# A hybrid mixer and expert layer: expert 2's weights fetched into another buffer, two gate steps and one matrix build moved

**Profile.** One profiled execution on the slowest core, in us unless ns is written; L12 is line 12 of the kernel. 1 busy time (PEld: TensorE's weight loads), 2 busy tenths in 40 slices (PEclk: granted clock), 3 DMA queues, 4 the chain that ended last, 5 costly groups with the idle time before them and its releaser, 6 DMA issues.

```text
span 789.8 us, 10566 instructions
## 1 busy us (share of the span) xinstructions
PE 695.0 (88%) x3642; PEld 509.3 (64%) x3642; DVE 474.3 (60%) x800; ACT 350.6 (44%) x523; POOL 306.6 (39%) x407
## 2 busy tenths in 40 slices
PE   2999499988899999959999999999878999999940
PEld 2877367776676768747877777455675676666610
DVE  4799745784756569755642256112684777766617
ACT  5337468654665552113424431112253566655403
POOL 2495625443777778854600200000251233323100
PEclk9899799999999999979999999999897999999985
DMA  8431131202111222323243793010719999999436
GB/s 239 90 100 54 54 80 27 55 27 81 54 53 32 76 80 80 88 60 94 58 103 96 222 338 126 0 54 27 203 55 326 371 343 324 343 342 346 155 120 255
DMA packets 113682, 111.21 MB, mean 141 GB/s; under 512 B 15651, under 2 KB 101823, under 8 KB 113576
## 3 DMA queue, kind: packets, MB, share of 16 engines
q1 hardware_dynamic: 106944, 100.15, 40.3%
q0 software_dynamic: 6144, 9.95, 3.9%
q10 hardware_dynamic: 552, 0.56, 0.2%
HBM read 103.96 MB, written 12.66 MB: 148 GB/s over the span
## 4 chain that ended last, share of the span: by engine, by line
PE 48%; DVE 13%; issue 12%; POOL 10%; DMA 7%; SPq 6%; ACT 2%; POOLq 1%; DVEq 0%
PE big L847 7%; PE big L1107 7%; PE big L849 7%; PE big L848 7%; PE big L1194 4%; SPq L603 4%; POOL X L725 4%; POOL X L729 3%; PE tp L828 3%; PE big L1042 2%; SPq L607 2%; DMA r<-in_moe_w 2%; PE sc L1171 2%; PE sc L1172 2%; PE sc L1173 2%
## 5 line engine op out<-in xcount | busy, mean ns | idle before, releaser
L847 PE MATMUL big<-hnh,wh 128*128 128x512 f32 x336 | 136.3, 406 | 11.7 <-ACT r L1331 10.4
L848 PE MATMUL big<-hnl,wh 128*128 128x512 f32 x336 | 132.9, 396 | 0.0
L849 PE MATMUL big<-hnh,wl 128*128 128x512 f32 x336 | 132.9, 395 | 0.0
L492 DVE TENSOR_TENSOR wl<-wraw,wh 128x1024 fp32r<-128x1024 f32 x52 | 69.9, 1345 | 47.1 <-ACT wh L1272 45.9
L1272 ACT ACTIVATE wh<-wraw 128x1024 fp32r<-128x1024 f32 x58 | 60.6, 1052 | 58.9 <-PE big L849 28.8
L847 PEld LDWEIGHTS big<-hnh,wh 128*128 128x128 f32 x336 | 64.4, 192 | 33.5 <-issue 16.8
L849 PEld LDWEIGHTS big<-hnh,wl 128*128 128x128 f32 x336 | 64.2, 191 | 14.0
L848 PEld LDWEIGHTS big<-hnl,wh 128*128 128x128 f32 x336 | 64.4, 192 | 12.7
L1194 PE MATMUL big<-r,late 128*128 128x512 f32 x128 | 58.2, 597 | 4.2 <-DMA r<-in_moe_w 2.7
L1107 PE MATMUL big<-r,mix 128*128 128x512 f32 x128 | 57.8, 597 | 1.8 <-DVE mix L1804 1.5
L1171 PE MATMUL sc<-w13h,xgTh 128*128 128x512 f32 x128 | 53.7, 419 | 2.0 <-DVE xgTl L2084 1.9
(11 more groups left out here) (332 smaller groups left out, 1486.1 us busy)
## 6 DMA issues: line engine op xcount, KB each, us to landing
r<-in_moe_w SPq DMA_DIRECT2D x32, 1024.0 KB, 13.6
wraw<-in_w_in SPq DMA_DIRECT2D x38, 512.0 KB, 3.8
h<-in_moe_w SPq DMA_DIRECT2D x8, 1024.0 KB, 12.2
act<-in_moe_w SPq DMA_DIRECT2D x8, 1024.0 KB, 12.9
wraw<-in_w_branch SPq DMA_DIRECT2D x8, 512.0 KB, 4.2
r<-in_w_out SPq DMA_DIRECT2D x8, 512.0 KB, 7.8
r<-in_x SPq DMA_DIRECT2D x4, 512.0 KB, 6.3
wraw<-in_w_in SPq DMA_DIRECT2D x8, 256.0 KB, 3.5
```

Source lines behind the costliest of these rows:

```text
L492: tensor_tensor(wl[:, m % 2, :], wraw[:, m % WR, :], wh[:, m % 2, :].bitcast(f32), SUB).then_inc(lo_done(m)[0], 1)
L847: mmul(bank[:, :], w[0][:, k, :], rhs[0][:, k, :], start=(k == 0), stop=False)
L848: mmul(bank[:, :], w[0][:, k, :], rhs[1][:, k, :], start=False, stop=False)
L849: ins = mmul(bank[:, :], w[1][:, k, :], rhs[0][:, k, :], start=False, stop=(k == ks - 1))
```

**Timings so far.**

- median of 3 runs: 791.02 us (788.67 to 791.97)
- profiled execution: 791.52 us, span 789.8 us
- TensorE matmul busy: 695.0 us (88%)
- VectorE, ScalarE, GpSimd busy: 474.3, 350.6, 306.6 us
- granted TensorE clock, mean: 0.954
- granted clock, 592 to 600 us and 608.4 to 616 us: 0.66 and 0.60
- matmuls of tile 1's recurrent gates (L923, from 76.51 us): 3.65 us
- DMA share, 480 to 500 us and 500 to 520 us: 0.01 and 0.06
- DMA share and rate, 640 to 660 us: 1.01, 335 GB/s

**Task.**

```python
z = h @ w_in                         # q, k, v, xr, gr, u, gates
# recurrence: xc = conv(xr); r, i = sigmoid(xc @ w_r), sigmoid(xc @ w_i)
log_a = -LRU_C * r * jax.nn.softplus(-lam)
u = jnp.sqrt(-jnp.expm1(2.0 * log_a)) * (i * xc)
_, h = lax.associative_scan(_linear_combine, (jnp.exp(log_a), u), axis=1, reverse=reverse)
# state space: both directions scanned, then y = Re(C h) + D u
# mixed = sum over branches of (branch @ w_branch) * sigmoid(gate); x = x + mixed @ w_out
# experts, two of 16 for each token, w1 and w3 1024x256, w2 256x1024:
hg = jax.nn.silu(jnp.einsum('td,edf->tef', xt, w1[gi])) * jnp.einsum('td,edf->tef', xt, w3[gi])
y = y + jnp.einsum('tef,efd->td', hg * combine, w2[gi])
```

**Change tried.** Five edits. (1) Slots 2 and 3 of the expert weights change places: expert 2's now lie in `act`, which held the gates of branch 2, and are fetched once the last gate is used; expert 3's lie in `h2` and are fetched once the rows are stored and the first gather has landed. The squares that ScalarE wrote over `act` go to `U`. (2) In the first expert step VectorE multiplies the gate after one chunk of low parts instead of three, and copies the turned hidden rows before the third chunk. (3) ScalarE runs one small Silu beforehand. (4) In `EARLY`, tile 1's recurrent gates come behind the projections u3 and gr1, tile 2's behind gr2. (5) The forward output matrices of tile 1 are built on VectorE, before the lag kernels of tile 0, and no longer on GpSimd.

```diff
--- before.py
+++ after.py
@@ -102,8 +102,8 @@
 
 EARLY = [("P", ("xr", 0)), ("P", ("xr", 1)), ("P", ("xr", 2)), ("P", ("xr", 3)), ("C", 0), ("P", ("u", 0)),
          ("G", 0), ("P", ("gr", 0)), ("H", 0), ("P", ("u", 1)), ("P", ("u", 2)),
-         ("G", 1), ("P", ("gr", 1)), ("H", 1), ("P", ("u", 3)), ("X", 0), ("P", "k"), ("W", 0), ("U", 0), ("X", 1),
-         ("G", 2), ("P", ("gr", 2)), ("U", 1), ("S", 0), ("X", 2), ("H", 2), ("P", "v"), ("W", 1), ("D", 2), ("U", 2), ("X", 3),
+         ("P", ("u", 3)), ("X", 0), ("P", ("gr", 1)), ("G", 1), ("H", 1), ("P", "k"), ("W", 0), ("U", 0), ("X", 1),
+         ("P", ("gr", 2)), ("G", 2), ("U", 1), ("S", 0), ("X", 2), ("H", 2), ("P", "v"), ("W", 1), ("D", 2), ("U", 2), ("X", 3),
          ("P", ("gr", 3)), ("U", 3), ("S", 1), ("G", 3), ("P", ("q", 0)), ("V", 0), ("W", 2), ("D", 3), ("H", 3),
          ("P", ("q", 1)), ("S", 2), ("P", ("q", 2)), ("W", 3), ("P", ("q", 3)), ("S", 3), ("A", 0),
          ("P", ("g", 1, 0))]
@@ -360,7 +360,7 @@
         xg = xrp[:, 0:2048].rearrange("p (b d) -> p b d", b=2)
         w13 = [a.rearrange("p (w k f) -> p w k f", w=2, k=KT)
                for a in (r1[:, 0:2 * SLAB], r1[:, 2 * SLAB:4 * SLAB],
-                         h2[:, :, :].rearrange("p t d -> p (t d)"), act[:, :])]
+                         act[:, :], h2[:, :, :].rearrange("p t d -> p (t d)"))]
         w2s = [r1[:, (4 + i) * SLAB:(5 + i) * SLAB].rearrange("p (k f) -> p k f", k=2) for i in range(2)]
         sg = late[:, 0:512].rearrange("p (b f) -> p b f", b=2)
         hh = late[:, 512:1024].rearrange("p (b f) -> p b f", b=2)
@@ -609,6 +609,8 @@
 
             for h in range(2):
                 expert_w2(h, h)
+            sp.wait_ge(gate_used, 3 * KT)
+            expert_w13(2, 2)
             for t in range(NT):
                 if t == NT - 1:
                     sp.wait_ge(full["big"], BIG.index(("wo", NT - 1, 1)) + 1)
@@ -618,9 +620,7 @@
                 sp.dma_start(hn2_rows[t * P:(t + 1) * P, :], h2[:, t, :]).then_inc(h2_out, 16)
 
             sp.wait_ge(h2_out, 16 * NT)
-            sp.wait_ge(xg_in[1], 16)
-            expert_w13(2, 2)
-            sp.wait_ge(x1_sq, 2 * NT)
+            sp.wait_ge(xg_in[0], 16)
             expert_w13(3, 3)
             sp.wait_ge(w13_lo, KC)
             expert_w13(4, 0)
@@ -731,10 +731,9 @@
                     pool.sem_inc(pool_pass, 1)
 
             pool.wait_ge(full["big"], BIG.index(("pv", KT - 1)) + 1)
-            for ct in range(1, CT):
+            for ct in range(2, CT):
                 b = ct % 2
-                if ct >= 2:
-                    pool.wait_ge(full["big"], BIG.index(("y1", ct - 2, 1)) + 1)
+                pool.wait_ge(full["big"], BIG.index(("y1", ct - 2, 1)) + 1)
                 tv = [t.rearrange("p (g j c) -> p g j c", g=4, j=L + 1) for t in (tmpC, tmpD)]
                 power_up, c_of = output_factors(0, ct)
                 link(nc.gpsimd.tensor_tensor(tv[0], power_up(0), c_of(0), MUL))
@@ -745,7 +744,7 @@
                 link(nc.gpsimd.tensor_tensor(tmpC, tmpC, tmpD, ADD))
                 nc.gpsimd.tensor_scalar(cp[:, b, 1].rearrange("p g m -> p (g m)"), tmpC, -1.0, None,
                                         MUL).then_inc(cp_ready, 1)
-                pool.wait_ge(cp_ready, ct)
+                pool.wait_ge(cp_ready, ct - 1)
 
             pool.wait_ge(full["tp"], TP.index(("y3", CT - 1)) + 1)
             pool.dma_start(g2b, norm2_g.partition_broadcast(P)).then_inc(late_in, 16)
@@ -1009,8 +1008,8 @@
                 branch(1, d)
             def ssm_kernels(ct):
 
-                if ct:
-                    pe.wait_ge(cp_ready, ct)
+                if ct >= 2:
+                    pe.wait_ge(cp_ready, ct - 1)
                 pe.wait_ge(cp_back, ct + 1)
                 pe.wait_ge(bbd_ready, 2 * ct + 2)
                 for name, d, off in (("kf", 0, 0), ("kb", 1, C)):
@@ -1489,7 +1488,7 @@
                 t, h = divmod(u, 2)
                 act_e.wait_ge(*emptied("big", ("wo", t, h)))
                 cols = slice(h * 512, (h + 1) * 512)
-                fn(act[:, u * 512:(u + 1) * 512], xres[:, t, cols], ACT.Square, accum_out=ssq2[:, u:u + 1]).then_inc(x1_sq, 1)
+                fn(U[:, (2 + h) * 512:(3 + h) * 512], xres[:, t, cols], ACT.Square, accum_out=ssq2[:, u:u + 1]).then_inc(x1_sq, 1)
                 act_e.wait_ge(x1_sq, u + 1)
                 if h == 0:
                     fn(half2[:, t:t + 1], ssq2[:, u:u + 1], ACT.Identity, scale=1.0 / D, bias=epsb).then_inc(x1_half, 1)
@@ -1515,6 +1514,7 @@
                              scale=g2c[:, k:k + 1])
                     if k % 4 == 3:
                         ins.then_inc(first_hi, 1)
+            fn(sm[:, 83:84], epsb, ACT.Silu)
             act_e.wait_ge(full["sc"], SC.index(("rank", 1)) + 1)
 
             def step(i, slot, second, first=False, last=False):
@@ -1907,6 +1907,8 @@
                         rest_of(("p", 0, d // 2))
                     for step, ct in SSM_STEPS.get((b, d), []):
                         if step == "K":
+                            if ct == 0:
+                                output_matrices_back(1, (0,))
                             lag_kernels(ct)
                             if (b, d) == (0, 2):
                                 rest_of(("g", 0, 2))
@@ -2100,16 +2102,20 @@
 
             def step(i, slot, first=False, last=False):
                 h = slot % 2
-                for c in range(0 if last else KC - 1):
+                for c in range(0 if last else 1 if first else KC - 1):
                     w13_parts(i + 1, (slot + 1) % 4, c)
                 gated_hidden(i, h)
+                for c in range(1 if first else KC - 1, KC - 1):
+                    w13_parts(i + 1, (slot + 1) % 4, c)
+                    if c == 1:
+                        hidden_turned(i, h)
                 if not last:
                     w13_parts(i + 1, (slot + 1) % 4, KC - 1)
                     if not first:
                         rows_in(i + 1, 1 - h)
                 if not first:
                     rows_done(i - 1, 1 - h)
-                hidden_turned(i, h)
+                    hidden_turned(i, h)
 
             first_rows(0)
             for c in range(2, KC):
```

**Effect.** The kernel needs nearly the same time, 0.29% more.

The changed kernel took 793.0 us (median of 20 runs, 788.52 to 795.3) where the kernel before took 790.43 us (20 runs, 788.67 to 793.69). The ratio is 1.0029, 95% interval 1.0015 to 1.0042: slower by 0.3%, 2.3 us by the ratio. The profiled execution took 793.69 us, span 792.0 us.

A forecast was written before the change was run, and what follows sets the result against it. TensorE was taken to bound the kernel, idling at three places before half-speed matmuls; experts -9, output matrices -4 and recurrent gates +1.5 sum to -11.5, giving 779.5 us, range 774 to 786.

The forecast's parts named there:

- the experts: Expert stage: earlier weights for expert 2, shorter first wait and full clock put TensorE 10 us ahead; 9 us booked.
- the output matrices: Output matrices: the 8.83 us wait for GpSimd goes, products start near 341 instead of 345.7; minus 5, less 1: 4.
- the recurrent gates: Early projections: u3's earlier start and 3.65 us of later gates come out even; tile 2's gates holding ScalarE: plus 1.5 us.
- The first half of that step: Recurrent gates: TensorE's 10.38 us wait ends at 86.5 instead of 90.5, 3.65 us of gates move behind it: even.
- The strongest way to the other side: Tiles 1 and 2's moved gates delay the state scan by 6 us, DMA takes back most expert gain: 795 us; slower 0.03.
- The start: Expert stage: first wait halves to 2 us, expert 1 at full clock (another 2), expert 2 right behind the outputs (about 6).
- this limit: Expert stage: full DMA engines, 2 MB taken out (6 us at 345 GB/s) and third expert's earlier issue cap what is kept.
- The chain: Output matrices: behind the GpSimd wait, products need the turned states, a VectorE copy ending at 342.2, expected near 341.

**Why the prediction was wrong.**

The prediction was 779.5 us, from a gain of 9 us at the experts, 4 us at the output matrices and a loss of 1.5 us at the recurrent gates. The kernel took 793.0 us against 790.43, 0.3% slower. All three terms were too favourable, the gates' by far the most.

**Main cause: the recurrent gates cost 7.7 us, not 1.5.** With only the old order of the early list put back, the changed kernel took 784.42 us, ratio 0.9931 against 1.0029. This alone turns a gain of 5 to 6 us into a loss of 2.3. The step of the prediction that failed is the delay it booked behind the moved gates: 1.5 us, for ScalarE at tile 2 alone. TensorE was 9.4 us late at the first attention scores.

- The first half of that step held, nearly. The prediction let the projection u3 start in place of the projection gr1, as soon as its low part is ready (86.5 us instead of 90.5), set this against 3.65 us of gates that come later, and called it even. u3 started at 88.17 us (its low part was ready at 88.12, since VectorE's two scans ahead of it began at 82.00 us and not at 80.39; with the old order other executions had them at 80.5 to 82.0 too), and the next work that both orders share, the turning of the first input matrices, came 0.75 us late (111.06 against 110.31 us). The gates had been free, since TensorE ran them ahead of a wait; but the new wait also ended 2.4 us earlier.
- ScalarE does sigmoids, exp, tanh, the root and their table loads for a tile in one piece. Moved behind gr1, tile 1's piece ends at 113.27 us, ahead of the copies that empty the banks TensorE turns the matrices into: a wait of 3.24 us against 1.25 in the trace before, and the delay is 2.74 us. The prediction looked at this for tile 2 only (it booked 1.5; TensorE waited 2.90) and not for tile 1.
- Each of these waits is followed by work at 1.2 GHz: after TensorE had been idle for 3.24 us, its granted clock was 0.50 from 116 to 122 us, where it had been 1.00. From the wait to the chunk inputs of tile 0 the delay grew from 2.74 to 4.94 us with no further wait of TensorE in between. The wait at tile 2 and the slow work behind it brought it to 9.4. At this place the prediction priced the wait and not the matmuls behind it.

The first scores, and with them GpSimd's state scan, start 9.4 us late. With tile 2's gates put back and tile 1's left late the kernel took 788.58 us, so the cost is split between the two moves, about 4 us each. The strongest way to the other side in the prediction was this mechanism, with 6 us for the delay; the kernel being slower at all got a chance of 0.03.

The long wait itself was for VectorE, where u3's low part stands behind two scans. With that one low part made on GpSimd in the changed kernel, u3 followed u2 without a gap, the scores came 2.8 us earlier, and the kernel took 787.36 us; with the old order put back instead it took 784.42.

**Experts: 4.1 us instead of 9; the mechanism right, the size off.** The expert edits alone gave 785.91 us, ratio 0.9948. The start went as predicted: the first wait fell from 3.87 to 1.58 us, expert 1 ran at full clock (in the stretch 580 to 600 us the granted clock rose from 0.83 to 1.00), and expert 2 started 7.5 us earlier against expert 0. The lead of about 10 us, clock included, was there: the outputs behind expert 2's hidden layer started 10.4 us earlier against expert 0 than before. It was not kept: at the last expert 6.1 us were left in this kernel, and 3.7 to 5.3 in four others with the same edits. TensorE's waits for `w2` rose from 2.7 us to 5.9 in this kernel and 9.2 in the changed one. The prediction named this limit and then booked nearly all of the lead. With three quarters of each later `w2` not fetched, so that the outputs differ, 10.7 us of lead shrank only to 9.2, and the same edits gained 6.2 us: full DMA engines take back 2 to 3 us, though each gain is known to about 1.5. Why the gain by the times is smaller than the lead in the traces (4.1 against 6.1 us, 6.2 against 9.2) stays open; the profiled executions of the two kernels compared lay up to 3 us off their medians. This is a stretch of the expert stage in windows (granted clock, DMA share and GB/s are the last three columns), before and then after:

```profile
680.00:700.00 20.00, 18.86 (x82) 13.31 (x80) 13.78 (x18) 11.07 (x14) 5.98 (x6) 1.00 0.97 334
```

```profile
680.00:700.00 20.00, 17.97 (x74) 12.52 (x73) 12.70 (x17) 10.02 (x13) 6.20 (x6) 1.00 0.93 321
```

TensorE has 2 us of idle time in 20 although the clock is full, and the DMA engines move no more than before. The Trainium skill's page "Perfetto Trace Analysis", section "Roofline", puts a core's share of HBM bandwidth at 358 GB/s and says that one core alone may go above it, up to about 120%. The windows of 20 us here reach 361 and mostly 321 to 351, so they sit near the share and not near the higher bound; which limit holds them there no run separated.

**Output matrices: 1.3 us of the 4, not told from nothing.** The chain was read rightly: the wait for GpSimd went, and the products then waited for the copy of the turned states, which ended at 342.1 us with the early order as before (341 was expected). But the gain was counted from one execution with a long wait of 8.83 us. In three further executions in which these matrices were built as before, on GpSimd, that wait was 2.7, 2.7 and 5.7 us, and the products started at 344.4, 344.2 and 343.4 us instead of 345.6. Against 342.1 this is 1.3 to 3.5 us, and in the times it was 1.3 us (ratio 0.9931 with the matrices on VectorE, 0.9948 without), which the intervals do not tell from zero.

Taken apart by these kernels, the result is 7.7 - 4.1 - 1.3 = 2.3 us slower. The three terms are differences of ratios along one path of kernels, so their sum is the measured 0.3% by construction; each is known to about 1.5 us.

**What to carry to other kernels.**

Before moving work later on a waiting engine, follow the wait past the engine that it names to what that engine itself stood behind: here the long wait ended behind the same two scans on VectorE in both orders. Then compare both orders at the next piece of work that they share, not by the lengths of their waits. On an engine that works in order, count the whole piece that moves (activations, table loads), and look who needs that engine next, for every tile that moves; add the matmuls that run at the lower clock behind each new wait. A lead won at the head of a stage with full DMA engines is worth only what the transfers let through, and a wait between two engines that vary from one execution to the next is best sized from more than one.

**What the runs showed of the hardware.**

The copy of 128x2048 floats from SBUF to SBUF on VectorE took 2.41 us in the trace before, with GpSimd at work on the output matrices beside it, and 1.22 us in the changed kernel, with GpSimd free of them. In all six other kernels it took 1.21 or 1.22 us, and GpSimd had nothing to do beside it; in three of them GpSimd does build these matrices, but had ended before the copy began. This row is from VectorE's timeline in the kernel with the early order put back:

```profile
340.85 1.22 DVE L1883 COPY r<-X 128x2048 f32<-128x2048 f32 x1
```

The Trainium skill's page "SBUF — State Buffer", section "Who interferes with whom", says that VectorE, in a mode that uses two ports, and GpSimd exclude each other for whole instructions. The durations here go the same way, 2.41 us beside a busy GpSimd and at most 1.22 beside an idle one; the slow one was seen once, and no run isolated the pair of instructions.

Between executions of kernels that do the same work up to there, GpSimd's state scan began its last step at 330.0, 326.1, 325.8 and 328.2 us. That spread of 4 us is as large as the gain that was predicted at this place.
